# A streaming encoder step on one core: expert loops of 11 steps in place of 12, the overflow fill moved, one adaLN group moved into the projections

**Trace summary.** The page is one execution under the profiler, slowest core; times in us unless marked ns, Lnnn a source line. Parts: engine busy times, 40 slices in busy tenths (PEclk is TensorE's granted clock), DMA queues, the critical chain, the costliest instruction groups (busy, mean ns, idle before and its releaser), DMA issues.

```text
span 1351.5 us, 13239 instructions
## 1 busy us (share of the span) xinstructions
PE 1095.9 (81%) x5104; PEld 516.6 (38%) x5104; DVE 408.2 (30%) x876; ACT 234.0 (17%) x491; POOL 188.7 (14%) x329
## 2 busy tenths in 40 slices
PE   3898289999989627999997798679827999998990
PEld 0455144443323213444454344444413434433330
DVE  3645710101001038255116565332562010010005
ACT  2121010010000023111112565211200100010011
POOL 6100210000000030000011863220021000000003
PEclk8897689999989767999999799889958999999995
DMA  9999878998989883555442400955136799899955
GB/s 361 391 416 388 329 241 325 426 368 355 372 338 420 318 303 102 202 188 190 154 156 70 115 1 1 284 143 228 57 151 218 290 422 380 346 389 343 423 226 214
DMA packets 53532, 359.68 MB, mean 266 GB/s; under 512 B 7187, under 2 KB 7683, under 8 KB 34428
## 3 DMA queue, kind: packets, MB, share of 16 engines
q1 hardware_dynamic: 32512, 285.79, 53.8%
q0 software_dynamic: 19424, 72.53, 15.8%
q10 hardware_dynamic: 1532, 0.49, 0.2%
HBM read 330.26 MB, written 34.29 MB: 270 GB/s over the span
## 4 chain that ended last, share of the span: by engine, by line
PE 71%; DVE 10%; DMA 7%; issue 5%; POOL 4%; ACT 2%; SPq 0%; ACTq 0%; POOLq 0%; DVEq 0%
PE pb L898 37%; PE pb L1079 15%; PE pb L807 3%; DMA ring<-in_ada_w_dram 2%; POOL ring L771 2%; PE pb L890 2%; PE pb L837 2%; PE pb L1028 1%; PE pb L1176 1%; PE pb L1233 1%; POOL xs_d L677 1%; DVE h L1856 1%; DMA mod<-in_cache_k_dram 1%; PE pb L1013 1%; PE pb L923 1%
## 5 line engine op out<-in xcount | busy, mean ns | idle before, releaser
L898 PE MATMUL pb<-ring,h 128*32 128x512 f32 (+2 forms) x1344 | 348.4, 610 | 30.2 <-DVE h L1856 23.8
L1079 PE MATMUL pb<-ring,hT_raw 128*128 128x512 f32 x512 | 226.7, 600 | 1.3 <-DVE hT_raw L1667 0.8
L898 PEld LDWEIGHTS pb<-ring,h 128*32 128x32 f32 (+2 forms) x1344 | 128.6, 146 | 215.8 <-issue 214.6
L898 PE MATMUL pb<-ring,hT_raw 128*32 128x512 f32 (+2 forms) x672 | 172.1, 601 | 14.1 <-issue 12.6
L1079 PEld LDWEIGHTS pb<-ring,hT_raw 128*128 128x128 f32 x512 | 96.9, 192 | 118.0 <-issue 116.4
L1870 DVE COPY hT_raw<-pb 128x512 f32<-128x512 f32 x24 | 16.6, 692 | 364.0 <-PE pb L898 364.0
L898 PEld LDWEIGHTS pb<-ring,hT_raw 128*32 128x32 f32 (+2 forms) x672 | 64.0, 146 | 118.6 <-issue 116.8
L707 POOL DMA_DIRECT2D ys_d<-hT_raw x24 | 13.0, 544 | 548.0 <-DVE hT_raw L1870 548.0
L807 PE MATMUL pb<-ring,cT 128*32 128x512 f32 x448 | 60.5, 668 | 21.2 <-DMA ring<-in_ada_w_dram 21.2
L1864 DVE TENSOR_TENSOR h<-pb,h 128x512 f32<-128x512 f32 x24 | 16.6, 692 | 177.8 <-PE pb L898 177.8
L1370 ACT ACTIVATE h<-pb 128x512 f32<-128x512 f32 x24 | 14.3, 597 | 291.8 <-PE pb L890 291.8
(11 more groups left out here) (329 smaller groups left out, 1111.7 us busy)
## 6 DMA issues: line engine op xcount, KB each, us to landing
ring<-in_w_up_dram SPq DMA_DIRECT2D x32, 2048.0 KB, 12.2
ring<-in_w_down_dram SPq DMA_DIRECT2D x32, 2048.0 KB, 12.0
ring<-in_w_gate_dram SPq DMA_DIRECT2D x32, 2048.0 KB, 10.6
ring<-in_ada_w_dram SPq DMA_DIRECT2D x24, 2048.0 KB, 10.1
ys_d<-hT_raw POOLq DMA_DIRECT2D x24, 512.0 KB, 10.9
ring<-in_kv_ada_w_dram SPq DMA_DIRECT2D x4, 2048.0 KB, 9.9
ring<-in_w_kvf_dram SPq DMA_DIRECT2D x4, 2048.0 KB, 13.5
h<-xs_d POOLq DMA_DIRECT2D x14, 512.0 KB, 8.3
```

The costliest lines, as they stand in the source:

```text
L898: last = T.matmul(bank[c0:c0 + c, :], lhs[:, c0:c0 + c], w[:, cols], start=start, stop=stop, tile_position=(0, c0))
L1079: last = T.matmul(bank[:, :], hT[:, k, col[t]:col[t] + P], w[:, k * 512:(k + 1) * 512], start=(k == 0), stop=(k == KC - 1))
```

**Timings so far.**

| what | value |
|---|---|
| time before, median of 3 | 1348.87 us (1346.2 to 1351.35) |
| the profiled execution | 1353.39 us, span 1351.5 us |
| PE busy | 1095.9 us (81%) |
| DVE / ACT / POOL busy | 30% / 17% / 14% |
| chain that ended last | PE 71%, DVE 10%, DMA 7%, issue 5%, POOL 4%, ACT 2% |
| expert products (L898) in the chain | 37% |
| HBM traffic | 364.5 MB, mean 270 GB/s |

**Reference program.**

```python
def _adaln(c, w, b, n):
    return jnp.split(jax.nn.silu(c) @ w + b, n, axis=-1)

def _moe(h, w_router, b_router, w_gate, w_up, w_down):
    scores = jax.nn.softmax(logits, axis=-1)          # logits = h @ w_router
    ...  # best group of 4 experts, then the top 2 inside it -> combine (B, T, 16)
    for e in range(N_EXPERTS):
        act = jax.nn.silu(h @ w_gate[e]) * (h @ w_up[e])
        term = combine[..., e:e + 1] * (act @ w_down[e])
        y = term if y is None else y + term
    return y

for layer in range(DEPTH):                            # DEPTH = 2
    sh1, sc1, g1, sh2, sc2, g2 = _adaln(c, ada_w[layer], ada_b[layer], 6)
    ...  # mixer A (layer 0) or shared K/V, q, attention, w_o (layer 1)
    x = x + g1[:, None, :] * y
    h = _modulate(x, norm_g[layer, 1], sh2, sc2)
    x = x + g2[:, None, :] * _moe(h, ...)
```

**Change tried.** Both expert loops have a new PATTERN: three steps for one expert ("B"), two for pairs ("P") and three double steps for three experts ("S"), 11 steps for 16 places instead of 12. Three places hold 128 rows, six hold 96 and seven hold 64 (before: seven, two and seven). Expert 0 takes the first place (128 rows) and expert 1 the second (now 96 rows); the others go by rank as before. The capacity and the row of a place come from tables. The writes that fill the overflow part of the result buffer (10 tiles of 512 KB from DRAM to DRAM), issued between two late steps of layer 0's loop before, are issued ahead of the first scatter, as soon as the first loads into slots 2 and 3 have landed. Group 4 of the adaLN units (units 16 to 19) is loaded and used in the projections too, through two late buffers instead of one; its first load waits for the last down product of layer 0's loop, its second for all but one combined tile. The order of the first six expert loads, some buffer addresses and PSUM banks change with it.

```diff
--- before.py
+++ after.py
@@ -53,9 +53,8 @@
 
 
 
-    PATTERN = "BBPBBBPBTPB"
+    PATTERN = "BSPBSPBS"
     HALF = P // 2
-    CAPS = (P, 96, HALF)
     LANES, PLACE_CAP, PLACE_ROW, PLACE_STEP = [], [], [], []
     for kind in PATTERN:
         q, n = len(PLACE_CAP), len(LANES)
@@ -72,13 +71,13 @@
             PLACE_STEP += [n, n]
         else:
             LANES.append([(q, 0, 96, 0), (q + 1, 96, 32, 0)])
-            LANES.append([(q + 1, 0, 32, 32), (q + 2, 32, 96, 0)])
-            PLACE_CAP += [96, HALF, 96]
-            PLACE_ROW += [n * P, n * P + 96, (n + 1) * P + 32]
+            LANES.append([(q + 1, 0, HALF, 32), (q + 2, HALF, HALF, 0)])
+            PLACE_CAP += [96, 96, HALF]
+            PLACE_ROW += [n * P, n * P + 96, (n + 1) * P + HALF]
             PLACE_STEP += [n, n + 1, n + 1]
     NSTEP = len(LANES)
-    FIRST_RANK = [sum(c > cap for c in PLACE_CAP) for cap in CAPS]
-    PLACE_RANK = [FIRST_RANK[CAPS.index(c)] + PLACE_CAP[:q].count(c) for q, c in enumerate(PLACE_CAP)]
+    PLACE_RANK = [0, 1] + [2 + sum(c > PLACE_CAP[q] for c in PLACE_CAP[2:]) + PLACE_CAP[2:q].count(PLACE_CAP[q])
+                           for q in range(2, NE)]
     YROWS = NSTEP * P + NOV * P
     TAB_OV, TAB_OVX, TAB_N, TAB_ID = NE, NE + NOV, NE + 2 * NOV, NE + 2 * NOV + 1
 
@@ -106,15 +105,16 @@
     wd_v = w_down.rearrange("l e (p k) f -> (l e) p (k f)", k=KE)
     G_SLOT, U_SLOT, D_SLOT = 0, 2, 4
     OV_SLOTS = (2, 3, 4)
-    ADA_BANK = (0, 1, 0, 1, 0, 7, 1)
+    ADA_BANK = (0, 1, 0, 1, 7, 1, 1)
     NPE = NE // 2
 
 
 
 
-    EARLY = 20
-    ADA_AFTER = (1, 3, 6, 8, 11, 13, 16, 18)
+    EARLY = 16
+    ADA_AFTER = (0, 1, 2, 3, 5, 6, 7, 8, 11, 13, 16, 18)
     ada_slot = [n % 6 for n in range(EARLY)]
+    late_buf = [0, 1] * 4 + [1] * 4
     before0 = [ada_slot.count(s) for s in range(6)]
     unit_count = [ada_slot[:n + 1].count(ada_slot[n]) for n in range(EARLY)]
     before_proj = [n + NPE for n in before0]
@@ -158,7 +158,7 @@
         qq = rf[:, 13312:13312 + NT * D].rearrange("p (t d) -> p t d", t=NT)
         vv = rf[:, 18432:18432 + NT * D].rearrange("p (t d) -> p t d", t=NT)
 
-        yg = [rf[:, c:c + 2 * D].rearrange("p (r n) -> p r n", r=2) for c in (12288, 14336, 20480, 22528, 16384)]
+        yg = [rf[:, c:c + 2 * D].rearrange("p (r n) -> p r n", r=2) for c in (8192, 10240, 12288, 14336, 22528)]
         kT = hf[:, 0:KC * TOK].rearrange("p (k t) -> p k t", k=KC)
         qT = hT
         nfb = rf[:, 0:NH * SEQ].rearrange("p (h t k) -> p h t k", h=NH, t=TP)
@@ -167,7 +167,7 @@
                 for b, c0 in enumerate((0, 128, 384, 768))] for i in range(2)]
         oo = rf[0:DEC, 14624:14624 + D]
         S_sb = rf[:, 14336:16384].rearrange("p (b n) -> p b n", b=4)
-        partT_f = rf[:, 17408:17408 + TOK]
+        partT_f = rf[:, 21504:21504 + TOK]
         mf = mod[:, :, :, :].rearrange("p a s d -> p (a s d)")
         ck = [v.rearrange("p (t n) -> p t n", t=CT) for v in (mf[:, 0:2048], rf[:, 16384:18432])]
         cv = [v.rearrange("p (t n) -> p t n", t=CT) for v in (mf[:, 2048:4096], rf[:, 8192:10240])]
@@ -176,7 +176,7 @@
         SK = PAST + DEC
         Ss = rf[:, 13568:13568 + SK]
 
-        ada_late = rf[:, 13312:17408]
+        ada_late = [rf[:, 17408:21504], rf[:, 13312:17408]]
         PTs = rf[:, 11392:11392 + (CT + 1) * P].rearrange("p (t n) -> p t n", t=CT + 1)
 
         ident = sb("ident", [P, P])
@@ -238,6 +238,7 @@
         tie = sb("tie", [P, NE])
         place_rank = sb("place_rank", [P, NE])
         place_row = sb("place_row", [P, NE])
+        place_cap = sb("place_cap", [P, NE])
         key = sb("key", [P, NE])
         order = sb("order", [P, NE])
         cap = sb("cap", [P, NE])
@@ -271,7 +272,7 @@
         spread_dve = sem("spread_dve")
         cachep_zero = sem("cachep_zero")
         slot_loaded = [sem(f"slot{i}_loaded") for i in range(6)]
-        late_loaded = sem("late_loaded")
+        late_loaded = [sem(f"late{i}_loaded") for i in range(2)]
         unit_used = sem("unit_used")
         x_loaded = sem("x_loaded")
         small_loaded = sem("small_loaded")
@@ -450,11 +451,14 @@
                 load(ada_slot[n], ada_src[n])
 
             def late_unit(n):
+                b = late_buf[n - EARLY]
                 if n == EARLY:
-                    sp.wait_ge(combined, NT)
+                    sp.wait_ge(E.down, 2 * NSTEP)
+                elif n == EARLY + 1:
+                    sp.wait_ge(combined, NT - 1)
                 else:
-                    sp.wait_ge(unit_used, n)
-                sp.dma_start(ada_late.rearrange("p (k n) -> p k n", k=2), ada_src[n]).then_inc(late_loaded, 16)
+                    sp.wait_ge(unit_used, n - 1 if n < EARLY + 8 else n)
+                sp.dma_start(ada_late[b].rearrange("p (k n) -> p k n", k=2), ada_src[n]).then_inc(late_loaded[b], 16)
 
             for n in range(2, EARLY):
                 unit(n)
@@ -481,7 +485,7 @@
                         sp.wait_ge(ab_loaded, 80 * 3)
                     load(slot, w(view, e))
 
-                order = ["u0", "u1", "d0", "d1", "g0", "g1"] if layer == 0 else ["u0", "d0", "u1", "d1", "g0", "g1"]
+                order = ["d0", "d1", "g0", "g1", "u0", "u1"] if layer == 0 else ["u0", "d0", "u1", "d1", "g0", "g1"]
                 for n, (kind, e) in enumerate(order):
                     if layer == 0:
                         if n < 2:
@@ -517,8 +521,8 @@
                         if PLACE_STEP[q] == n:
                             refill(kind, q + 2)
                 if layer == 0:
+                    sp.wait_ge(E.up, NSTEP)
                     for u in range(2):
-                        sp.wait_ge(E.gate, PLACE_STEP[NE - 2 + u] + 1)
                         load(u, proj_src[u])
 
                 n_ov = sp.value_load(tabi[0:1, TAB_N:TAB_N + 1], min_val=0, max_val=NOV)
@@ -532,14 +536,18 @@
                         sp.sem_inc(passed_sp, 1)
 
             experts(0)
-            late_units = iter(range(EARLY, NADA))
-            late_unit(next(late_units))
+            late_unit(EARLY)
+            late_unit(EARLY + 1)
             for c in range(4 * NT + 1):
                 if c and c % NT == 0:
                     sp.wait_ge(proj_done, c)
                     load((c // NT + 1) % 2, proj_src[c // NT + 1])
-                if c in ADA_AFTER[:-1]:
-                    late_unit(next(late_units))
+                if c in ADA_AFTER:
+                    i = ADA_AFTER.index(c)
+                    if i < 6:
+                        late_unit(EARLY + i + 2)
+                    elif 7 <= i < 11:
+                        late_unit(EARLY + i + 1)
             sp.wait_ge(proj_act, 2 * NT)
             sp.wait_ge(proj_dve, 2 * NT)
             sp.dma_start(v_prompt[0].rearrange("(t p) h d -> p t (h d)", p=P), vv[:, 0:TP, :]).then_inc(kv_out, 16)
@@ -630,6 +638,7 @@
             for q in range(NE):
                 link(g.memset(place_rank[:, q:q + 1], float(PLACE_RANK[q])))
                 link(g.memset(place_row[:, q:q + 1], float(PLACE_ROW[q])))
+                link(g.memset(place_cap[:, q:q + 1], float(PLACE_CAP[q])))
             g.memset(LF[:, :, :], 0.0).then_inc(consts, 1)
 
             pool.wait_ge(x_loaded, 16 * NT)
@@ -669,6 +678,14 @@
             g.dma_start(xs_d[NASSIGN:XROWS, :], x_prompt[0, 0:P, :]).then_inc(tail_stored, 16)
             load_g(1)
 
+            def fill_rows():
+
+                for slot in range(2, 4):
+                    pool.wait_ge(slot_loaded[slot], 16 * (before0[slot] + 1))
+                for j in range(0, NOV, TP):
+                    m = min(TP, NOV - j) * P
+                    g.dma_start(ys_d[(NSTEP + j) * P:(NSTEP + j) * P + m, :], x_prompt[0, 0:m, :]).then_inc(rows_filled, 16)
+
             def dispatch(layer):
                 pool.wait_ge(rows_ready, layer + 1)
                 pool.wait_ge(tail_stored, 16)
@@ -694,10 +711,6 @@
                     load_ab(2)
 
                 for n in range(NSTEP):
-                    if layer == 0 and n == NSTEP - 2:
-                        for j in range(0, NOV, TP):
-                            m = min(TP, NOV - j) * P
-                            g.dma_start(ys_d[(NSTEP + j) * P:(NSTEP + j) * P + m, :], x_prompt[0, 0:m, :]).then_inc(rows_filled, 16)
                     if n + 2 < NSTEP:
                         pool.wait_ge(E.tx, 2 * (b + n) + 2)
                         load_x(n + 2)
@@ -726,6 +739,7 @@
                             in_offset=bass.IndirectOffsetOnAxis(ap=posi[0:rows[t], 1, r, t:t + 1], axis=0),
                         ).then_inc(yg_loaded[t], 16)
 
+            fill_rows()
             dispatch(0)
             load_ab(3)
 
@@ -793,15 +807,16 @@
 
                 bank = pb[ADA_BANK[grp]]
                 if grp >= 2 and units[0] == 0:
-                    pe.wait_ge(ada_staged, grp - 1)
+                    pe.wait_ge(ada_staged, grp - 1 if grp < 6 else grp)
                 for u in units:
                     n = 4 * grp + u
                     if n < EARLY:
```

(23 more changed lines are left out.)

**Estimate beforehand.** The prediction took TensorE's expert steps and the weight loads as alternating limits. Gains of 9 us (layer 1), 26 us (layer 0) and 1 us (early stage), with group 4 at zero, made 36 us: 1348.9 - 36 = 1313 us, between 1296 and 1332.

**Effect.** The kernel now needs 0.61% less time.

The changed kernel takes 1342.3 us (median of 9 runs, 1340.5 to 1344.2) against 1351.7 us before in the same comparison, ratio 0.9939 (0.9922 to 0.9956): 0.6% faster. The forecast was 1313 us. The profiled execution took 1343.2 us, its span is 1341.7 us.

What follows compares the result with a forecast made beforehand.

Steps and rivals of the forecast that it cites:

- the limit named for the loops: Both expert loops: weight loads limit; all 16 experts' weights still come, so 15 to 18 us of the saved step return.
- together zero: Between the loops: group 4's four units cost 7.4 us; earlier first two loads take most of a 7.5 us wait.
- The loop's sum: Layer 1's expert loop with 11 steps: 277 to 280 us, a gain of about 9 us.
- The middle term: Expert loop: 12 experts or 36 loads at about 5.7 us each take 205 us.
- The first: Expert loop: refills are due from the end of the third gate product, about 64 us into the loop.
- the last: Expert loop: after the loads comes the last down product, 8 us.
- The fill: Layer 0's loop gains about 26 us; the fill moves into the routing, where the queues have room.
- The early stage: Ahead of the first loop: group 4's units were nearly off the path, 1 us gained.
- The other side: Either layer: more experts exceed their places; one overflow tile adds about 40 us per layer, 1390 us; slower had chance 0.06.

**Why the prediction was wrong.**

The forecast was 36 us of gain; 9.4 us came. The direction was right, and so was the limit named for the loops, the weight loads. Three terms were mis-sized, and one of them, group 4's "together zero", rested on a wait that was none. Against the traces the forecast is 12.6 us short between the loops, 12.3 us in the two loops and 1.8 us ahead of them.

**The main cause.** Three runs split the outcome. By the medians, moving group 4 of the adaLN units alone, with the load order and addresses that go with it, made the kernel 13 us slower (1350.8 to 1364.2 us), issuing the fill early gave 16 us (to 1348.4 us), and taking out the twelfth expert step gave only 6 us (to 1342.3 us) of the 2 x 24 us of TensorE work in it. The step gave so little because the 96 MB of weights of each layer take as long as before and the 11-step loop has become the length of its loads. In layer 1's loop the DMA engines are busy for 252 us with 11 steps and were for 251 us in the kernel before, and with 11 they are full for 206 us on end. With refills of 1 MB in place of 2 MB (half of each refilled slot keeps old weights) the loops of 11 steps shrank from 284.9 and 285.7 us to 263.8 and 262.2 us, and the twelfth step was then worth 19.7 and 23.2 us. Issuing one gate load later moved the waits from the down products to the gate and up products and left the loop at 286.1 us. So the size of the loads sets the length, not the place of that load in the order and not the step pattern itself.

**The loop's sum, in its terms.** The prediction said: refills for 12 experts are due from 64 us into the loop, take 205 us, and one down product of 8 us follows, 277 to 280 us. The middle term was about right (206 us with full engines, two of the loads issued behind them). The first was too long and the last too short. Two experts' slots come free at the end of the third gate product, and as gate products run ahead of the down product of the step before, that is 48 us into the loop, not 64. And the stretch behind the full engines is the whole last step, 32 us, not 8: the last expert's up and down loads are issued at 1274.2 and 1291.2 us, when their slots come free, so that nothing could be loaded sooner and the DMA engines are mostly idle (share 0.40). 48 + 206 + 32 = 286 us: these are the measured stretches of the loop, so their sum shows where the forecast's terms were off and is no forecast itself. Layer 0's loop came to nearly the same 284.9 us, from 304.8 us, with full engines for 204 us of it and a DMA share of 0.63 in its last 32 us. Each loop ended 6 us longer than forecast, and the two together gave 22.7 us in place of 35.

**The fill.** The fill writes the overflow rows of the result buffer. The prediction had it leave layer 0's loop and fit in where the routing is. Right: it is worth 16 us (1364.2 us with the fill late, 1348.4 us with it early, both with 12 steps and group 4 moved), all of it in layer 0's loop, 305.4 to 287.5 us. But at this place the room for it comes from moving group 4, which the prediction did not see. With 11 steps and the early fill but the four units left in their early place, the kernel took 1349.0 us: the fill met the scatters, the last of them landed after 16.0 us in place of 3.7, and the first loop began at 194.6 us in place of 180.1.

**Group 4 in the projections: "together zero".** This step failed by its whole size. The stretch between the loops grew by 12.6 us. The prediction let most of a 7.5 us wait for the first late unit pay for the 7.4 us of four more units, and that wait was not one: the chain runs through the load because it ended last, but TensorE was busy with a projection tile up to 0.58 us before it. What TensorE did there, on a line of the time order of the kernel before (start us, us, engine, line, op, out<-in, count, idle before):

```profile
527.15 7.03 PE L1079 MATMUL pb<-ring,hT_raw 128*128 128x512 f32 x16
534.75 1.92 PE L807 MATMUL pb<-ring,cT 128*32 128x512 f32 x16 [0.58 <-DMA ring<-in_ada_w_dram]
```

So only 0.6 us could go. The 12.6 us, from one trace against the other: 3.5 us until the first combined rows (the last store of the results took 8.5 us to land in place of 4.9, with two projection weights and the first late unit issued up to 11 us before it; it took 8.2 to 8.9 us in the other kernels that move group 4 and 3.8 us in the one that does not, though no run took the late unit alone away); 0.9 us from there to the end of the unit behind the second tile; 7.7 us in the remaining projections, of which three units more are 3 x 1.85 = 5.6 us and a tile at a lower granted clock (8.8 us in place of 7.1) most of the rest; 0.6 us after them. The slow tile is not the move's: it took 8.8 us in the kernel with 11 steps, the early fill and group 4 as before, too. In the six kernels with group 4 moved the stretch takes 550.5 to 557.1 us, in the two without 543.6 and 544.5 us. So by the means the move costs 9 us there, and taken alone 13 us of the whole by the medians (1364.2 us against 1350.8 us).

**The early stage.** One microsecond of gain was forecast and 0.8 us of loss came; the four units were nearly off the path there, as the prediction said, and the 1 us it counted for them did not come.

**The other side.** An overflow tile would have turned the result around. None ran in either layer of the changed kernel. Its price, estimated at 40 us, is 49.6 us, measured in the 11-step kernel with halved refills, whose old weights changed the row counts of layer 1 so that one ran.

**What to carry to other kernels.**

When a loop does products and streams their weights, and both take nearly the same time, add up the busy time of the DMA engines over the loop before you count a removed step as gain: here 252 us of loads in a loop of 288 us left 36 us, and most of those lie at the start and in the last step, where no buffer is free to load into. Take a wait that the chain shows as the gain only as far as the waiting engine was idle in front of it: here 0.6 us of 7.5. And judge moves of traffic together: moving group 4 cost 13 us by itself and made room for an early fill worth 16 us; the move without the fill left the kernel slower, and the fill without the move left it, 11 steps included, nearly where it was (1349.0 us).

**What the runs showed of the hardware.**

The granted clock fell while TensorE waited for weights, was still low when the products went on, and came back while they ran. The down products of a step take 7.1 us at full clock; behind the 7.6 us wait in layer 1 they took 8.6 us, and in that stretch of 24 us the granted clock was 0.86 of full speed, a mean of stretches at 1.2 and at 2.4 GHz (columns as in the tables by window above; clock, DMA share and GB/s last):

```profile
1118.00:1142.00 24.00, 16.56 (x56) 6.83 (x56) 1.39 (x3) 1.53 (x3) 1.59 (x3) 0.86 1.01 414
```

The same in finer windows, the second half of the wait and the time behind it:

```profile
1121.00:1125.40 4.40, 0.00 (x0) 0.03 (x1) 0.00 (x0) 0.00 (x0) 0.00 (x0) 0.58 1.01 428
1125.40:1130.00 4.60, 4.60 (x16) 1.59 (x18) 0.00 (x0) 0.00 (x0) 0.00 (x0) 0.66 1.02 435
1130.00:1134.00 4.00, 4.00 (x21) 1.28 (x17) 0.00 (x0) 1.08 (x2) 0.00 (x0) 1.00 1.02 430
```

TensorE in time order there, the product behind the wait and the next:

```profile
1125.40 8.62 PE L913 MATMUL pb<-ring,hT_raw 128*64 128x512 f32 x32 [7.64 <-issue]
1133.95 7.13 PE L913 MATMUL pb<-ring,h 128*128 128x512 f32 x16
```

A wait for weights of 7.6 us thus costs 9.1 us. The chain has 15.7 us for the two products behind this wait (8.6 + 7.1) and 16.7 us behind the other long one of the loop (7.3 us), where 14.2 us are the time at full clock: 4 us of the 23.5 us by which layer 1's loop is longer than with halved refills are the clock's.
